# One-core diffusion step with a mixture of experts: the shared expert's gate and up products split in two, other engines for a subtraction and for the bias loads

### What is the reference?

```python
def ada_mod(cvec, w_ada, b_ada):
    m = jax.nn.silu(cvec) @ w_ada + b_ada
    return jnp.split(m[..., None, :], 6, axis=-1)
...
scores = jax.nn.sigmoid((t @ router_w).astype(jnp.float32))
biased = scores + router_bias
# the best 4 of 8 groups, then the best 8 of their experts: top_e; wts from scores
gate = jnp.einsum('tk,tke->te', wts, jax.nn.one_hot(top_e, N_EXPERTS, dtype=jnp.float32))
act = jax.nn.silu(jnp.einsum('td,edf->tef', t, w_gate)) * jnp.einsum('td,edf->tef', t, w_up)
routed = jnp.einsum('tef,efd->td', act * gate[:, :, None], w_down)
shared = (jax.nn.silu(t @ sh_gate) * (t @ sh_up)) @ sh_down
return routed + shared
```

### Which lines change?

Four pieces, in both layers:

- The convolution's vectors and the output norm are counted on `vec_in` in place of `small_in`; TensorE waits for `vec_in` ahead of their transposes and for `small_in` one projection unit later.
- The four loads of `b_ada` for the later chunks go from ScalarE's queue to SyncE's, just ahead of the shared expert's weights, behind a wait for the last of ada's copies of the layer.
- The third part of h is written by VectorE, as the difference of the second remainder and the second part; before, VectorE subtracted in place and ScalarE copied to the third part.
- Of stream 1's shared products the row blocks up to 3 raise `sh_low`, for which slot 4's up weights wait; block 4 follows, block 5 comes between the gathers of pass 0, 6 and 7 behind the second gather. The transposes of the shared activations go behind the gate and up products of pass 0, into banks 7 and 6.

```diff
 # SyncE
                     else:
+                        sp.wait_ge(s["ada_kept"], past("ada_kept") + ADA_LATER)
+                        load_bias(sp, layer, ADA_FIRST, ADA_CHUNKS, s["bias_in"])
                         load_gate_up(sp, pre_slot(n), [A[w][layer] for w in ("sh_w_gate", "sh_w_up")], s["shared_in"],
                                      "(k p) n -> p k n")
...
                         for r0, r1, name in ((R_DW, R_DWB, "conv_dw"),):
-                            dma_in(sp, vec[r0:r1, :], A[name][layer], s["small_in"])
+                            dma_in(sp, vec[r0:r1, :], A[name][layer], s["vec_in"])
...
                 def up_free(k):
                     if k < SLOTS and expert_slot(k) == 4:
-                        sp.wait_ge(s["sh_gu"], past("sh_gu") + STREAMS)
+                        sp.wait_ge(s["sh_low"], past("sh_low") + 1)
 # TensorE
                 project(I_CONV, slice(0, 4))
-                pe.wait_ge(s["small_in"], past("small_in") + 16 * N_SMALL)
                 pe.wait_ge(s["vec_in"], past("vec_in") + 16 * N_VEC)
...
                 project(I_CONV, slice(4, 5))
                 pe.wait_ge(s["proj_kept"], past("proj_kept") + 1)
+                pe.wait_ge(s["small_in"], past("small_in") + 16 * N_SMALL)
...
-                shared_gate_up(1, range(3, KT)).then_inc(s["sh_gu"], 1)
+                shared_gate_up(1, range(3, 4)).then_inc(s["sh_low"], 1)
+                shared_gate_up(1, range(4, 5))
...
                 gather(6, G[0], 0).then_inc(s["X_shown"], 1)
-                for st in range(STREAMS):
-                    pe.wait_ge(s["sh_act"], past("sh_act") + st + 1)
-                    a_in = acts[:, st, :].rearrange("t (p j) -> t j p", j=2)
-                    for j in range(2):
-                        last = nc.tensor.transpose(bank(4 + st, P * j, P * (j + 1)), a_in[:, j, :], ident[:])
-                    last.then_inc(s["sh_turned"], 1)
+                shared_gate_up(1, range(5, 6))
                 pe.wait_ge(s["X_kept"], past("X_kept") + 1)
                 gather(6, G[0], 1).then_inc(s["X_shown"], 1)
+                shared_gate_up(1, range(6, KT)).then_inc(s["sh_gu"], 1)
+                pe.wait_ge(s["sh_act"], past("sh_act") + 1)
...
-                pe.wait_ge(s["sh_kept"], past("sh_kept") + STREAMS)
                 for p in range(PASSES):
...
                     gate_up_pass(q, tiles(p)).then_inc(s["gu_done"], 1)
                     if p == 0:
+                        turn_shared()          # the transposes, into SHARED_BANKS = (7, 6)
+                        pe.wait_ge(s["sh_kept"], past("sh_kept") + STREAMS)
                         shared_down()
 # ScalarE
-                    if g == ADA_LATER - ADA_GLA + 1:
-                        act.wait_ge(s["ada_kept"], past("ada_kept") + ADA_LATER)
-                        load_bias(act, layer, ADA_FIRST, ADA_CHUNKS, s["bias_in"])
...
-                for st in range(STREAMS):
-                    act.wait_ge(s["rest2"], past("rest2") + st + 1)
-                    split_h(2, st).then_inc(s["hs3"], 1)
...                 # silu of stream 0, both copies of X, silu of stream 1, then both copies of the turned activations
 # VectorE
-                rest(1, "hs2", "rest2", st)
+                def third_part(st):
+                    dve.wait_ge(s["hs2"], past("hs2") + st + 1)
+                    tt(hs[:, 2, st], h_by_k[:, st], hs[:, 1, st], ALU.subtract).then_inc(s["hs3"], 1)
```

More of the change, by code:

```diff
@@ L149 @@
 Y_BANKS = (7, 6)
+SHARED_BANKS = (7, 6)
 R_DW, R_DWB, R_LNG, R_LNB, R_ON, R_QN, R_KN, R_END = 0, 31, 32, 33, 34, 35, 36, 37
@@ L159 @@
 PER_LAYER = dict(
-    chunk_in0=16 * 7, chunk_in1=16 * 6, chunk_in2=16 * 6, small_in=352, vec_in=128, norm_in=48, attn_in=160,
+    chunk_in0=16 * 7, chunk_in1=16 * 6, chunk_in2=16 * 6, small_in=16 * 16, vec_in=16 * 14, norm_in=48, attn_in=160,
     shared_in=48, gate_in0=416, gate_in1=384, gate_in2=416, gate_in3=416, gate_in4=416, down_in0=208,
@@ L170 @@
     scored=2, g2_shown=1, g2_kept=1, hs1=2, hs2=2, hs3=2, ordered=1, placed=1, order_kept=1, tables_shown=1, tables_kept=1,
-    order_shown=1, sorted_shown=1, order_ready=1, rest1=2, rest2=2, chosen_ready=1, counted=1, places=1,
-    sh_gu=2, sh_silu=2, sh_act=2, sh_turned=2, sh_kept=2, sh_done=2, G_ready=26, S_ready=26, X_shown=52,
+    order_shown=1, sorted_shown=1, order_ready=1, rest1=2, chosen_ready=1, counted=1, places=1,
+    sh_low=1, sh_gu=2, sh_silu=2, sh_act=2, sh_turned=2, sh_kept=2, sh_done=2, G_ready=26, S_ready=26, X_shown=52,
     X_kept=52, gu_done=26, silu_done=26, act_done=26, turned=26, turn_kept=26, Y_shown=52, Y_kept=52,
@@ L453, in build @@
     down_in = [s["down_in0"], s["down_in1"], s["down_in2"], s["down_in3"], s["down_in4"]]
-    N_SMALL, N_VEC, N_ATTN = 22, 8, 2 * HEADS + 2
+    N_SMALL, N_VEC, N_ATTN = 16, 14, 2 * HEADS + 2
     with nc.Block() as block:
@@ L509, in _ @@
                         for r0, r1, name in ((R_DW, R_DWB, "conv_dw"),):
-                            dma_in(sp, vec[r0:r1, :], A[name][layer], s["small_in"])
+                            dma_in(sp, vec[r0:r1, :], A[name][layer], s["vec_in"])
                         for r, name in ((R_DWB, "conv_dw_b"), (R_LNG, "conv_ln_g"), (R_LNB, "conv_ln_b")):
-                            dma_in(sp, vec[r:r + 1, :], A[name][layer:layer + 1, :], s["small_in"])
-                        dma_in(sp, vec[R_ON:R_ON + 1, 0:DV], A["gla_out_norm"][layer:layer + 1, :], s["small_in"])
-                        dma_in(sp, vec[R_ON:R_ON + 1, DV:2 * DV], A["gla_out_norm"][layer:layer + 1, :], s["small_in"])
+                            dma_in(sp, vec[r:r + 1, :], A[name][layer:layer + 1, :], s["vec_in"])
+                        dma_in(sp, vec[R_ON:R_ON + 1, 0:DV], A["gla_out_norm"][layer:layer + 1, :], s["vec_in"])
+                        dma_in(sp, vec[R_ON:R_ON + 1, DV:2 * DV], A["gla_out_norm"][layer:layer + 1, :], s["vec_in"])
                         for r, name in ((R_QN, "na_q_norm"), (R_KN, "na_k_norm")):
@@ L1133, in _, with turn_shared @@
                 gather(6, G[0], 0).then_inc(s["X_shown"], 1)
-                for st in range(STREAMS):
-                    pe.wait_ge(s["sh_act"], past("sh_act") + st + 1)
-                    a_in = acts[:, st, :].rearrange("t (p j) -> t j p", j=2)
-                    for j in range(2):
-                        last = nc.tensor.transpose(bank(4 + st, P * j, P * (j + 1)), a_in[:, j, :], ident[:])
-                    last.then_inc(s["sh_turned"], 1)
+                shared_gate_up(1, range(5, 6))
                 pe.wait_ge(s["X_kept"], past("X_kept") + 1)
                 gather(6, G[0], 1).then_inc(s["X_shown"], 1)
+                shared_gate_up(1, range(6, KT)).then_inc(s["sh_gu"], 1)
+                pe.wait_ge(s["sh_act"], past("sh_act") + 1)
+                def turn_shared():
+                    for st in range(STREAMS):
+                        pe.wait_ge(s["sh_act"], past("sh_act") + st + 1)
+                        a_in = acts[:, st, :].rearrange("t (p j) -> t j p", j=2)
+                        for j in range(2):
+                            last = nc.tensor.transpose(bank(SHARED_BANKS[st], P * j, P * (j + 1)), a_in[:, j, :], ident[:])
+                        last.then_inc(s["sh_turned"], 1)
                 def shared_down():
@@ L1464, in _, with shared_silu @@
                 nc.scalar.copy(tables, ps[0:EXPERTS, 6, :].rearrange("p (a n) -> p a n", a=4)).then_inc(s["tables_kept"], 1)
-                for st in range(STREAMS):
-                    act.wait_ge(s["rest2"], past("rest2") + st + 1)
-                    split_h(2, st).then_inc(s["hs3"], 1)
-                for st in range(STREAMS):
+                def shared_silu(st):
                     act.wait_ge(s["sh_gu"], past("sh_gu") + st + 1)
                     nc.scalar.activation(silu[:, st, :], bank(4 + st, 0, FF), ACT.Silu).then_inc(s["sh_silu"], 1)
+                shared_silu(0)
                 def keep_X(b, half):
@@ L1477, in _ @@
                 keep_X(0, 0).then_inc(s["X_kept"], 1)
+                act.wait_ge(s["X_shown"], past("X_shown") + 2)
+                keep_X(0, 1).then_inc(s["X_kept"], 1)
+                shared_silu(1)
                 for st in range(STREAMS):
                     act.wait_ge(s["sh_turned"], past("sh_turned") + st + 1)
-                    nc.scalar.copy(sh_actT[:, st, :], bank(4 + st, 0, FF)).then_inc(s["sh_kept"], 1)
-                act.wait_ge(s["X_shown"], past("X_shown") + 2)
-                keep_X(0, 1).then_inc(s["X_kept"], 1)
+                    nc.scalar.copy(sh_actT[:, st, :], bank(SHARED_BANKS[st], 0, FF)).then_inc(s["sh_kept"], 1)
                 act.wait_ge(s["places"], past("places") + 1)
@@ L1806, in _, with first_rest @@
                 link(last)
[L1808 to L1812, removed]
+                def first_rest(st):
+                    dve.wait_ge(s["hs1"], past("hs1") + st + 1)
+                    tt(h_by_k[:, st], h_by_k[:, st], hs[:, 0, st], ALU.subtract).then_inc(s["rest1"], 1)
```

(10 more changed lines are left out.)

### What does the profiler show before the change?

One profiled execution on the slowest core, in us unless ns is written; L12 is line 12 of the kernel. 1 busy time (PEld: TensorE's weight loads), 2 busy tenths in 40 slices (PEclk: granted clock), 3 DMA queues, 4 the chain that ended last, 5 costly groups with the idle time before them and its releaser, 6 DMA issues.

```text
span 1434.2 us, 28715 instructions
## 1 busy us (share of the span) xinstructions
PE 1325.9 (92%) x11906; PEld 689.8 (48%) x11957; DVE 557.2 (39%) x1390; ACT 380.6 (27%) x693; POOL 97.8 (7%) x320
## 2 busy tenths in 40 slices
PE   4999999999999898998789999999999989999895
PEld 3676856444444343443356666654344434434341
DVE  3291656233334232332235637433333323324322
ACT  1414215222222221232223231432222212213220
POOL 7300600000000000000000024000000000000000
PEclk9999999999999999999999999999999999999998
DMA  9665975999999999999964775559999999999995
GB/s 351 224 232 197 387 258 205 346 404 419 422 420 420 420 420 387 422 420 410 422 216 159 269 259 196 234 230 361 414 422 421 419 421 420 421 399 420 421 412 221
DMA packets 110469, 499.19 MB, mean 348 GB/s; under 512 B 14961, under 2 KB 20989, under 8 KB 60925
## 3 DMA queue, kind: packets, MB, share of 16 engines
q1 hardware_dynamic: 109820, 496.19, 86.7%
q0 software_dynamic: 384, 1.05, 0.2%
q10 hardware_dynamic: 128, 0.03, 0.0%
HBM read 495.15 MB, written 2.10 MB: 347 GB/s over the span
## 4 chain that ended last, share of the span: by engine, by line
PE 77%; DMA 12%; DVE 3%; ACT 3%; SPq 2%; issue 2%; POOL 0%; ACTq 0%; DVEq 0%
PE ps L1094 27%; PE ps L1113 11%; PE ps L1080 8%; PE ps L1120 7%; PE ps L783 5%; DMA ring<-in_exp_w_up 5%; DMA store<-in_exp_w_up 4%; PE ps L964 4%; PE ps L780 3%; PE ps L379 3%; DMA ring<-in_w_ada 2%; SPq L405 2%; PE ps L895 1%; PE ps L725 1%; PE ps L1147 1%
## 5 line engine op out<-in xcount | busy, mean ns | idle before, releaser
L1094 PE MATMUL ps<-ring,h 128*32 128x512 f32 x2592 | 373.5, 621 | 43.4 <-DMA store<-in_exp_w_up 25.1
L1094 PEld LDWEIGHTS ps<-ring,h 128*32 128x32 f32 x2592 | 105.9, 114 | 246.6 <-issue 246.6
L1094 PE MATMUL ps<-store,h 128*32 128x512 f32 x736 | 197.2, 616 | 13.7 <-DMA ring<-in_exp_w_up 10.1
L1113 PE MATMUL ps<-ring,work 128*32 128x512 f32 x1296 | 191.5, 598 | 1.5 <-ACT work L1491 1.5
L1080 PEld LDWEIGHTS ps<-tm,work 128*128 128x128 bf16 x2496 | 144.4, 98 | 44.3 <-issue 43.1
L1080 PE MATMUL ps<-tm,work 128*128 128x128 bf16 x2496 | 156.9, 219 | 0.3 <-ACT h L1473 0.2
L1885 DVE TENSOR_TENSOR work<-work,ps 128x256 f32<-128x256 f32 x52 | 21.9, 421 | 280.5 <-ACT work L1487 280.5
L1120 PE MATMUL ps<-s,hot 128*128 128x512 bf16 x350 | 108.2, 379 | 7.9 <-issue 7.9
L1891 DVE TENSOR_SCALAR store<-ps,sm 128x512 f32<-128x512 f32 x100 | 74.8, 748 | 103.2 <-PE ps L1113 103.2
L1496 ACT CAST s<-store 128x512 bf16<-128x512 f32 x100 | 61.8, 618 | 179.1 <-DVE store L1891 179.1
L783 PE MATMUL ps<-ring,store 128*128 128x512 f32 (+1 forms) x256 | 98.6, 540 | 0.3 <-ACT work L1307 0.3
(11 more groups left out here) (324 smaller groups left out, 1439.4 us busy)
## 6 DMA issues: line engine op xcount, KB each, us to landing
ring<-in_exp_w_gate SPq DMA_DIRECT2D x102, 1024.0 KB, 12.7
ring<-in_exp_w_up SPq DMA_DIRECT2D x102, 1024.0 KB, 15.0
ring<-in_exp_w_down SPq DMA_DIRECT2D x102, 1024.0 KB, 15.5
ring<-in_w_ada SPq DMA_DIRECT2D x24, 2048.0 KB, 11.7
store<-in_exp_w_gate SPq DMA_DIRECT2D x26, 1024.0 KB, 15.4
store<-in_exp_w_up SPq DMA_DIRECT2D x26, 1024.0 KB, 17.9
work<-in_exp_w_down SPq DMA_DIRECT2D x26, 1024.0 KB, 13.8
ring<-in_w_in SPq DMA_DIRECT2D x6, 2048.0 KB, 13.0
```

The source lines that it names most:

```text
L1094: last = mm(ps[first:first + TILE, 4, :], X_e[:, b, kt, first:first + TILE], gate_up(slot, kt), start=(kt == 0), stop=(kt == KT - 1))
L1113: last = mm(ps[first:first + TILE, y_bank, :], turn[:, P * j + first:P * j + first + TILE], down(slot, j, half), start=(j == 0), stop=(j = ...
```

### How fast was the old version?

| | |
|---|---|
| time, median of 3 runs | 1437.44 us (1437.01 to 1439.48) |
| profiled execution, span | 1434.2 us |
| TensorE matmul busy | 1325.9 us (92%) |
| TensorE weight load busy | 689.8 us (48%) |
| VectorE / ScalarE / GpSimd busy | 557.2 / 380.6 / 97.8 us |
| DMA | 499.19 MB, mean 348 GB/s |
| chain that ended last | TensorE 77%, DMA 12%, VectorE 3%, ScalarE 3%, SyncE's queue 2% |

### What was predicted before the run?

The prediction took TensorE to bound the kernel where the change acts, the expert weights waiting for buffers it frees. Sum: 1437.4 - 1.7 (vectors' wait) - 0.5 (bias loads), 0 for the shared expert, = 1435.2 us, range 1432.3 to 1437.3.

### What happened to the run time?

The edit hardly moved the run time (-0.3%).

| | before | after |
|---|---|---|
| time, median of 20 runs each | 1437.29 us (1433.82 to 1445.62) | 1433.95 us (1429.86 to 1437.92) |
| ratio to before, with its 95% interval | | 0.997 [0.996, 0.998] |
| profiled execution, span | 1434.2 us | 1431.0 us |
| TensorE matmul busy | 1325.9 us | 1325.8 us |

The account below looks back on a forecast made before the run.

Parts of the forecast that it names:

- The wait ahead of the transposes of the convolution's vectors: Layer 0: TensorE's 1.75 us wait, released by the load of the router's bias, goes; about 1.7 us saved.
- The bias loads: Layer 1: with SyncE issuing them in place of ScalarE, 0.5 us saved of TensorE's 1.46 us wait for GpSimd.
- The split of the shared expert's products: Each layer: first pass starts about 1.2 us earlier, the turns' wait takes it back; 0, 0.4 us either way.
- The early up weights of the fifth slot: Up weights start some 3.5 us sooner into DMA engines 0.18 busy; next loads wait for TensorE again, so nothing gained.
- The strongest way to the other side: Turns' wait over 1 us in each layer, SyncE bringing biases and shared weights late: about 1439 us; slower given 0.05.
- The forecast's premise: TensorE sets the end where the change acts, so its lost time ahead of the expert passes is what counts.

### Why was the prediction right, and where a size was off?

The forecast was 1435.2 us, 2.2 us less than before, from three terms; measured were 1433.95 us, 3.3 us less. That lies inside the range of 1432.3 to 1437.3, but by its width: the ratio of 0.997 [0.996, 0.998] means 2.9 to 5.7 us less, so the sum was too small. The greater chance, 0.57, was on a change within 0.2%; it came out as the 0.38 for a greater gain had it. The change is faster because TensorE no longer waits, in layer 0, for loads that the work behind the wait does not read: with that piece alone the kernel took 1435.67 us for 1438.92 in the same series, ratio 0.9975 [0.9959, 0.9991]; that piece and the bias loads together gave 0.9967 [0.9954, 0.9981], as much as the whole change (0.997). How much of it is the wait itself, and how much the clock behind it, is not shown.

- **The wait ahead of the transposes of the convolution's vectors, forecast at 1.7 us: the mechanism held, the size is uncertain.** The forecast took the 1.75 us of one trace. In three executions of kernels that still have the wait it was 1.75, 0.25 and 2.46 us, and in the last TensorE's granted clock fell to 0.50 behind it: the 16 matmuls that follow took 5.41 us where 3.72 is usual. With that the three cost 1.75, 0.25 and 4.15 us. Measured alone, the piece is worth 3.6 us, with an interval of 1.3 to 5.9, which holds the 1.7. In the traces of the kernel before and after, the wait of 1.75 us is gone, and the transposes start 1.36 us earlier, not 1.75, as TensorE came to them 0.39 us later (50.58 for 50.19).
- **A second step that the forecast did not have.** In layer 0's second turn of x (16 matmuls that transpose the second stream's x ahead of the router's logits) the profiled execution before ran at half clock (granted 0.50, 3.32 us), the one after at full clock (1.00, 2.02 us), which gave 1.26 us of the 3.2 between the two spans (1.63 at first, of which a wait for VectorE in the routing took some back). The idle time ahead of it is the same in both, 1.69 us. In all, of three traces with the old wait none had full clock there, of five without it three. With three matmuls (2.6 us) added to the changed kernel, ahead of the turn or behind it, the clock fell both times. Wherever it fell, 6.85 to 6.99 us passed from the turn's start to the row blocks of the shared expert, and 5.35 where it did not. So it is not shown that the change keeps the clock up there, nor what does.
- **The bias loads, forecast at 0.5 us for moving their issue from ScalarE to SyncE: the mechanism held, the times don't resolve it.** In the trace before, ScalarE's issue of 3.89 us in layer 1 kept the Exp that feeds GpSimd 0.6 us behind its input; after, TensorE's wait for GpSimd is 0.85 us for 1.46, and what follows moves by 0.60. Alone, the piece gave a ratio of 0.9998 [0.9981, 1.0015]. Nor is the 0.6 us there in every execution: with the loads left on ScalarE and only the vectors' wait taken away they took 3.39 us to issue, and TensorE waited 0.94. Over the eight traces the wait is 0.94 to 1.46 us in the three with the loads on ScalarE and 0.84 to 0.86 in the five with them on SyncE: 0.1 to 0.6 us saved. The Trainium skill, "DMA: Bandwidth & Descriptors", section "Issuing engines are not separate DMA queues", says that starting DMAs from several engines saves only the sequencer's time to start them. The trace agrees: the same four loads cost SyncE 3.53 us, and what ScalarE gained is the delay of one Exp.
- **The split of the shared expert's products, forecast at 0 in each layer: borne out.** With this part alone, and the third part of h on VectorE, for which the forecast had no term, pass 0 starts 1.26 us earlier against the logits, the forecast said 1.2; the transposes of the shared activations, now behind pass 0's products (0.74 us), and the wait of 0.50 us for their copies take it back. From the logits to the shared down product the shift changed by 0.02 us in layer 0 and 0.03 in layer 1, and that kernel took 1.0002 [0.9989, 1.0016] of the time before. That interval excludes a gain above 1.6 us, not a smaller one.
- **The early up weights of the fifth slot, which the split releases sooner, forecast to give nothing: borne out.** In layer 1 they are asked for at 941.25 us in place of 947.97, 3.4 us earlier than TensorE's own shift, and the DMA engines fill the hole (0.87 busy for 0.18). What follows still waits for buffers that TensorE frees at its own pace: the down weights asked for at 966.57 us before are asked for at 963.25 after, 3.32 us earlier, as much as TensorE itself. No shift grows there: 3.31 us at the shared down product, 3.2 at the end.
- **The strongest way to the other side, about 1439 us, did not come.** It had the wait for the turned shared activations at over 1 us in each layer and the shared weights late behind the bias loads. The wait is 0.50 us, and the shared weights, issued in layer 1 from 862.17 us on in place of 861.15, keep nobody waiting.

What stays open is how the 3.3 us divide between executions: the wait ahead of the vectors and the half clock each come and go by one to two microseconds, and one profile shows one draw of each. The expert passes add to that: from layer 0's shared down product to layer 1's first turn of x the eight traces took 474.1 to 476.4 us, the changed kernel 474.1, the kernel with the vectors' wait and the bias loads alone 476.4. What sets that is not shown. The forecast's premise, that TensorE's time ahead of the passes counts in full, is not shown by the times either: of 2.6 us of added TensorE work in layer 0 of the changed kernel the ratios show 1.6 us in one place (0.9981 for 0.997) and none in another (0.9970).

### What carries over to other kernels?

A semaphore that counts many small loads makes its first reader wait for the last of them: split it by reader, and wait where the data is read. Before a transfer is moved forward into a hole of the DMA traffic, look at what the next transfers wait for; where that is TensorE's progress, the hole only moves. And a reordering that hides one copy is worth what it does not pay back a few microseconds later: follow one instruction behind it through both traces. For a step of a microsecond one pair of traces is not enough: take several of the same code, and time the pieces apart.

### What did the runs show of the hardware that I had not expected?

The same wait for the same small loads was 0.25, 1.75 and 2.46 us in three executions of kernels that had not changed it: TensorE came to it at 51.01, 50.19 and 49.80 us, and the last load that it waited for was there at 51.26, 51.94 and 52.26. TensorE's clock fell to 1.2 GHz behind idle times that look alike: behind 1.69 or 1.70 us ahead of the second turn of x it fell in layer 0 in five of eight traces; behind the 1.75 us ahead of the vectors it did not fall, behind 2.46 us at the same place it did (the stretch from 54 to 56 us at 0.50). A stretch at half clock cost 1.6 us from the turn to the row blocks (6.98 for 5.35 us) and 1.7 us behind the vectors (5.41 for 3.72).
